# Attention values and key sums from one matmul, reciprocal on ScalarE, and another order of the first transfers

### Which function is being tuned?

```python
def attend(q, k, v, dist, valid, rel_bias):
    bias = rel_bias[:, jnp.clip(dist, -REL_CLIP, REL_CLIP) + REL_CLIP].astype(jnp.float32)
    s = jnp.einsum("bqhd,bkhd->bhqk", q, k, ...) * (A_HEAD_DIM ** -0.5) + bias
    ...
    p = jax.nn.softmax(s, axis=-1)
    return jnp.einsum("bhqk,bkhd->bqhd", p.astype(v.dtype), v)      # 8 heads of 64, band of 9 chunks of 64

def in_projection(x, norm_g, w_in, b_in):
    h = rms_norm(x, norm_g)
    z = jnp.einsum("btd,de->bte", h, w_in) + b_in                    # D_MODEL 1024, 6664 columns
    ...
# then an mLSTM branch (conv, SiLU, matrix memory) beside attend(), and
def merge_out(x, h_m, mz, h_a, az, gm, ga, w_bm, w_ba, w_out):
    u_m = jnp.einsum("btc,cd->btd", h_m * jax.nn.silu(mz), w_bm)
    u_a = jnp.einsum("btc,cd->btd", h_a * jax.nn.silu(az), w_ba)
    mix = jax.nn.sigmoid(gm) * u_m + jax.nn.sigmoid(ga) * u_a
    return x + jnp.einsum("btd,de->bte", mix, w_out)
```

### What does the change do?

The ones now stand in the weights: a key tile's values for two heads are stored as 64 values, 64 ones, 64 values, and one matmul with 128 output rows per head gives that head's values in one half of a bank and its sums in the other. pv has two matmuls where it had four. ScalarE takes the logarithm of the sums (two halves) and the exponential of its negative in a new step `a_rec`; VectorE multiplies in two halves. At the start the identity and the norm weights are transferred, then x; the other constants follow at the gate projection of the first tile, and the biases are loaded and exponentiated between the first pieces. The first two casts are issued at once and two are in flight at a time, with a semaphore each.

```diff
-                units.append(unit + ([(4, ("a_norm", T, r))] if i == len(ks) - 1 else []))
+                units.append(unit + ([(4, ("a_rec", T, r)), (4.5, ("a_norm", T, r))] if i == len(ks) - 1 else []))
         return staged(units)
     out = []
     for j in range(T.nsub):
         out += [[("cache", T, j, tk)] for tk in range(4)]
-        out += [[("score", T, j)], [("pv_s", T, j)], [("a_norm", T, j)], []]
+        out += [[("score", T, j)], [("pv_s", T, j)], [("a_rec", T, j), ("a_norm", T, j)], []]
...
-    out = interleave(x_steps(tiles[0])) + interleave(piece_steps(tiles[0], EARLY))
+    head = x_steps(tiles[0])
+    at = head.index([("gate_proj", tiles[0])])
+    out = interleave(head[:at + 1])
+    out += interleave(head[at + 1:] + [[("bias", tiles[0], u)] for u in range(3)], piece_steps(tiles[0], EARLY))
...
-        Vr = sb("Vr", [128, 2 * 4 * 512], BF16)
+        Vr = sb("Vr", [128, 2 * 4 * 4 * 192], BF16)
...
+        def values(slot, kt, h, n=128):
+            return Vp[0:n, slot, kt, h // 2, 64 * (h % 2):64 * (h % 2) + 128]
...
-                        take("X1", a_div, t, r)
-                    for bank in range(2):
-                        for hh in range(2):
-                            h = 2 * r + hh
-                            i = pe.i.matmul(pX[bank][HALF[hh], 128 * j0:128 * (j0 + n)],
-                                            lhsT=ones64[:] if bank else Vv[:, slot, kt, h * 64:(h + 1) * 64],
-                                            rhs=probs(k)[:, hh, :], start=first, stop=last, skip_group_check=True)
+                        take("X1", a_num, t, r)
+                    for hh in range(2):
+                        i = pe.i.matmul(pX[hh][:, 128 * j0:128 * (j0 + n)], lhsT=values(slot, kt, 2 * r + hh),
+                                        rhs=probs(k)[:, hh, :], start=first, stop=last, skip_group_check=True)
                     i.then_inc(*pv_part.up(t, r, k))
...
-            for hh in range(2):
-                act.wait_ge(stage_in, "relb", hh)
-                act.wait_ge(setup_v, "nrelc")
-                for h4 in range(4):
-                    h = hh * 4 + h4
-                    act.i.activation(out=stage[:, h4 * 256:(h4 + 1) * 256], in_=stage[:, h4 * 256:(h4 + 1) * 256],
-                                     func=AF.Exp, bias=nrelc[:, h:h + 1], scale=1.0).then_inc(*eb_exp.up(h))
-            act.wait_ge(stage_in, "s3")
-            for h in range(8):
-                act.i.activation(out=EBS3[:, h * 16:(h + 1) * 16], in_=stage[:, h * 16:(h + 1) * 16],
-                                 func=AF.Exp, bias=nrelc[:, h:h + 1], scale=1.0)
-                act.i.activation(out=EBSn[:, h * 16:(h + 1) * 16], in_=stage[0:16, 128 + h * 16:128 + (h + 1) * 16],
-                                 func=AF.Exp, bias=nrelc[0:16, h:h + 1], scale=1.0).then_inc(*eb_exp.up("s", h))
-            act.wait_ge(consts_in, "all")
...
+                elif name == "bias":
+                    u, = a
+                    act.wait_ge(setup_v, "nrelc")
+                    if u < 2:
+                        act.wait_ge(stage_in, "relb", u)
+                        for h4 in range(4):
+                            h = u * 4 + h4
+                            act.i.activation(out=stage[:, h4 * 256:(h4 + 1) * 256], in_=stage[:, h4 * 256:(h4 + 1) * 256],
+                                             func=AF.Exp, bias=nrelc[:, h:h + 1], scale=1.0).then_inc(*eb_exp.up(h))
+                    else:
+                        act.wait_ge(stage_in, "s3")
+                        for h in range(8):
+                            act.i.activation(out=EBS3[:, h * 16:(h + 1) * 16], in_=stage[:, h * 16:(h + 1) * 16],
+                                             func=AF.Exp, bias=nrelc[:, h:h + 1], scale=1.0)
+                            act.i.activation(out=EBSn[:, h * 16:(h + 1) * 16], in_=stage[0:16, 128 + h * 16:128 + (h + 1) * 16],
+                                             func=AF.Exp, bias=nrelc[0:16, h:h + 1], scale=1.0).then_inc(*eb_exp.up("s", h))
                 elif name == "gate_proj":
+                    act.wait_ge(consts_in, "all")
...
+                elif name == "a_rec":
+                    r, = a
+                    n = a_view(T, r)[0]
+                    act.wait_ge(pv_part, t, r, *((7,) if T.kind == "p" else ()))
+                    act.wait_free(a_free[t, r])
+                    for hh in range(2):
+                        i = act.i.activation(out=scr_a[HALF[hh], 0:n], in_=pX[hh][HALF[1 - hh], 0:n], func=AF.Ln)
+                    i.then_inc(*a_ln.up(t, r))
+                    act.wait_ge(a_ln, t, r)
+                    act.i.activation(out=scr_a[:, 0:n], in_=scr_a[:, 0:n], func=AF.Exp, scale=-1.0).then_inc(*a_div.up(t, r))
...
-            dve.wait_ge(consts_in, "all")
+            dve.wait_ge(head_in, "all")
+            def setup():
+                dve.wait_ge(consts_in, "all")
+                dve.i.tensor_copy(out=cmask[:], in_=stage[:, 0:128]).then_inc(*setup_v.up("cmask"))
...
+                elif name == "gate_proj" and not t:
+                    setup()
+                elif name == "bias" and a[0] < 2:
+                    for h4 in range(4):
+                        h = a[0] * 4 + h4
+                        dve.wait_ge(eb_exp, h)
+                        dve.i.tensor_tensor(out=EBMv[:, h, :, :], in0=v3(stage[:, h4 * 256:(h4 + 1) * 256], 2),
+                                            in1=vm[:, 1:3, :], op=ALU.mult).then_inc(*eb_done.up(h))
...
-                    dve.wait_ge(pv_part, t, r, *((7,) if T.kind == "p" else ()))
-                    dve.wait_free(a_free[t, r])
-                    n, out, num, gated = a_view(T, r)
-                    dve.i.reciprocal(out=scr_a[:, 0:n], in_=pX1[:, 0:n]).then_inc(*a_div.up(t, r))
+                    n = a_view(T, r)[0]
                     dve.wait_ge(a_div, t, r)
-                    dve.i.tensor_tensor(out=gated, in0=num, in1=gated, op=ALU.mult).then_inc(*a_num.up(t, r))
+                    for hh in range(2):
+                        i = dve.i.tensor_tensor(out=scr_a[HALF[hh], 0:n], in0=pX[hh][HALF[hh], 0:n], in1=scr_a[HALF[hh], 0:n], op=ALU.mult)
+                    i.then_inc(*a_num.up(t, r))
...
-            def cast(key, out, in_):
-                if casts:
-                    pool.wait_ge(cast_done, casts[-1])
-                casts.append(key)
-                pool.i.dma_start(out=out, in_=in_).then_inc(*cast_done.up(key))
+            def cast(pn):
+                c = len(casts) % NCAST
+                if len(casts) >= NCAST:
+                    pool.wait_ge(cast_done[c], casts[-NCAST])
+                casts.append(pn)
+                pool.i.dma_start(out=wscr[PIDX[pn]], in_=w_all[PIDX[pn]]).then_inc(*cast_done[c].up(pn))
+            pool.i.dma_start(out=wg[:], in_=w_g).then_inc(*wg_in.up("all"))
+            for pn in EARLY[:NCAST]:
+                cast(pn)
             pool.i.memset(ones4[:], 1.0).then_inc(*setup_p.up("ones4"))
             pool.i.memset(mhalf[:], -0.5).then_inc(*setup_p.up("mhalf"))
-            pool.i.memset(ones64[:], 1.0).then_inc(*setup_p.up("ones64"))
+            pool.i.memset(v3(Vr[:], 32)[:, :, 64:128], 1.0).then_inc(*setup_p.up("ones"))
             pool.i.memset(v3(vaug[:], 16)[:, :, 128:129], 1.0).then_inc(*setup_p.up("vaug"))
-            pool.wait_ge(consts_in, "all")
-            pool.wait_ge(setup_v, "cwh")
-            cast("wg", wg[:], w_g)
...
-            for out, in_ in [(ident_f[:], ident_d), (stage[:, 0:128], cmask_d), (stage[:, 128:256], blk_d),
-                             (stage[:, 256:640], vmask_d), (bfm[:], b_fm), (bg[:], b_g), (gx[:], gx_d), (cw[:], cw_d),
-                             (mg[:], mg_d), (gqk[:], gqk_d), (cb[:], cb_d), (btok[:], b_tm)]:
-                sp.i.dma_start(out=out, in_=in_).then_inc(*consts_in.up(consts_in.n))
-            sp.i.dma_start(out=relc[:], in_=relb_c).then_inc(*consts_in.up("all"))
-            sp.wait_ge(setup_v, "vmk")
-            sp.i.dma_start(out=stage[:, :], in_=relb_t[:, 0:1024]).then_inc(*stage_in.up("relb", 0))
-            sp.wait_ge(eb_done, 3)
-            sp.i.dma_start(out=stage[:, :], in_=relb_t[:, 1024:2048]).then_inc(*stage_in.up("relb", 1))
-            sp.wait_ge(eb_done, 7)
-            sp.i.dma_start(out=stage[:, 0:128], in_=relb_s3).then_inc(*stage_in.up("s3a"))
-            sp.i.dma_start(out=stage[0:16, 128:256], in_=relb_sn).then_inc(*stage_in.up("s3"))
+            sp.i.dma_start(out=ident_f[:], in_=ident_d).then_inc(*head_in.up("ident"))
+            sp.i.dma_start(out=gx[:], in_=gx_d).then_inc(*head_in.up("all"))
...
-                        sp.wait_ge(cast_done, pn)
+                        sp.wait_ge(cast_done[first_use.index(pn) % NCAST], pn)
...
+                if name == "gate_proj" and not t:
+                    for out, in_ in [(stage[:, 0:128], cmask_d), (stage[:, 128:256], blk_d), (stage[:, 256:640], vmask_d),
```

(94 more changed lines are left out.)

4 lines of the change are left out of this document (removed).

### Where does the old version spend its time?

The page is one execution under the profiler, slowest core; times in us unless marked ns, Lnnn a source line. Parts: engine busy times, 40 slices in busy tenths (PEclk is TensorE's granted clock), DMA queues, the critical chain, the costliest instruction groups (busy, mean ns, idle before and its releaser), DMA issues.

```text
span 1999.7 us, 27066 instructions; the slowest of 8 cores (1978.9 to 1999.7 us)
## 1 busy us (share of the span) xinstructions
PE 1473.9 (74%) x8032; PEld 669.9 (33%) x8032; DVE 969.1 (48%) x1775; ACT 774.8 (39%) x1615; POOL 304.8 (15%) x410
## 2 busy tenths in 40 slices
PE   0565576878888888766956667788878887878677
PEld 0222332333333333432423343333333333333223
DVE  2433483357534762256325444763475347723442
ACT  2325351265325642245213326432554255424331
POOL 1002112211131012000210021013111310131011
PEclk9978698998899899787976869899989988999779
DMA  2575158731244223332453353124412442134214
GB/s 85 116 162 153 54 127 168 218 120 64 85 158 161 83 85 121 115 112 104 148 172 138 116 194 129 64 89 174 159 64 85 158 158 85 69 132 158 90 43 147
DMA packets 56805, 243.08 MB, mean 122 GB/s; under 512 B 7436, under 2 KB 11316, under 8 KB 36536
## 3 DMA queue, kind: packets, MB, share of 16 engines
q1 hardware_dynamic: 55704, 223.45, 32.9%
q0 software_dynamic: 960, 17.90, 5.1%
HBM read 236.89 MB, written 40.17 MB: 139 GB/s over the span
## 4 chain that ended last, share of the span: by engine, by line
PE 35%; DVE 21%; DMA 16%; issue 12%; ACT 8%; POOL 5%; DVEq 1%; SPq 1%; ACTq 0%; POOLq 0%
DMA wscr<-w_all 7%; DVE sb_scr_a L1388 5%; PE ps_pB L700 4%; PE ps_pB L890 4%; PE ps_pA L890 3%; PE ps_pX L835 3%; DVE sb_cacc L1228 3%; DMA sb_ybuf<-x_p 3%; POOL sb_mixT L1529 3%; PE ps_pA L700 2%; PE ps_pTG L890 2%; PE ps_pB L718 2%; PE ps_pA L917 1%; DMA y_p<-sb_ybuf 1%; DVE sb_stage L1412 1%
## 5 line engine op out<-in xcount | busy, mean ns | idle before, releaser
L700 PE MATMUL ps_pB<-sb_hT,sb_wbuf 128*128 128x512 bf16 (+1 forms) x896 | 228.2, 404 | 10.6 <-DVE sb_scr_a L1266 3.7
L700 PE MATMUL ps_pA<-sb_hT,sb_wbuf 128*128 128x512 bf16 (+1 forms) x848 | 200.9, 382 | 23.5 <-DMA sb_wbuf<-wscr 19.4
L1228 DVE SCALAR_TENSOR_TENSOR sb_cacc<-sb_zbuf,sb_cw,sb_cacc 128x512 f32<-128x512 bf16 (+1 forms) x240 | 156.6, 661 | 46.1 <-ACT sb_zbuf L998 30.7
L835 PE MATMUL ps_pX<-sb_PT,sb_Vr 128*64 128x512 bf16 (+1 forms) x448 | 81.2, 351 | 70.2 <-DVE sb_scr_a L1390 51.4
L700 PEld LDWEIGHTS ps_pB<-sb_hT,sb_wbuf 128*128 128x128 bf16 x896 | 84.3, 108 | 120.3 <-issue 61.7
L1525 POOL TENSOR_TENSOR sb_haT<-sb_scr_a,sb_GA 128x512 bf16<-128x512 f32 (+1 forms) x34 | 41.6, 1223 | 509.9 <-DVE sb_scr_a L1390 509.9
L700 PEld LDWEIGHTS ps_pA<-sb_hT,sb_wbuf 128*128 128x128 bf16 x848 | 76.1, 103 | 122.8 <-issue 57.8
L1529 POOL TENSOR_TENSOR sb_mixT<-sb_stage 128x512 bf16<-128x512 f32 (+1 forms) x72 | 83.0, 1152 | 212.4 <-DVE sb_stage L1412 159.8
L890 PE MATMUL ps_pB<-sb_hT,sb_wbuf 128*128 128x512 bf16 (+1 forms) x424 | 105.9, 398 | 8.7 <-ACT sb_thg L1103 7.0
L1076 ACT ACTIVATE sb_PT<-ps_pSS 128x1024 bf16<-128x1024 f32 (+1 forms) x112 | 81.1, 724 | 75.7 <-PE ps_pSS L815 54.2
L1388 DVE RECIPROCAL sb_scr_a<-ps_pX 128x512 f32<-128x512 f32 (+1 forms) x34 | 108.3, 3185 | 1.2 <-PE ps_pX L835 0.9
(11 more groups left out here) (258 smaller groups left out, 2814.0 us busy)
## 6 DMA issues: line engine op xcount, KB each, us to landing
sb_wbuf<-wscr SPq DMA_DIRECT2D x153, 1024.0 KB, 4.9
wscr<-w_all POOLq DMA_DIRECT2D x17, 1024.0 KB, 11.8
sb_xin<-x_p SPq DMA_DIRECT2D x32, 512.0 KB, 5.8
sb_ybuf<-x_p SPq DMA_DIRECT2D x64, 256.0 KB, 5.4
y_p<-sb_ybuf SPq DMA_DIRECT2D x64, 256.0 KB, 3.9
v_p<-sb_scr_a SPq DMA_DIRECT2D x8, 256.0 KB, 2.2
k_p<-sb_scr_a SPq DMA_DIRECT2D x8, 256.0 KB, 2.1
sb_stage<-ck SPq DMA_DIRECT2D x8, 256.0 KB, 4.1
```

Of the source, the lines that this page charges most:

```text
L700: i = pe.i.matmul(pb[:, 0:NT], lhsT=wv8[ws][:, kc, c4 * 128:(c4 + 1) * 128], rhs=hTv[:, kc, 0:NT], start=(kc == 0), stop=(kc == 7))
L835: i = pe.i.matmul(pX[bank][HALF[hh], 128 * j0:128 * (j0 + n)], lhsT=ones64[:] if bank else Vv[:, slot, kt, h * 64:(h + 1) * 64], rhs=probs ...
L1228: i = dve.i.scalar_tensor_tensor(out=acc[:, c], in0=z, scalar=cw[:, 4 * ch + jt:4 * ch + jt + 1], in1=acc[:, c], op0=ALU.mult, op1=ALU.add)
```

### What were the times without the change?

| what | value |
|---|---|
| time, median of 3 runs | 2008.14 us (2003.99 to 2014.59) |
| profiled execution | 2001.24 us, span of the slowest core 1999.7 us |
| busy, share of the span | PE 74%, DVE 48%, ACT 39%, POOL 15% |
| mean granted TensorE clock of the eight cores | 0.861 to 0.873 |
| PE at L835 (pv), idle ahead of it | values 81.2 us busy, ones 75.9 us busy; 51.4 us idle until DVE L1390 in 20 waits |
| DVE reciprocal L1388 | x34, 108.3 us; 5% of the chain that ended last |
| PE at L700 and L718 idle until a weight load `sb_wbuf<-wscr` | 28.6 us (19.4, 5.5 and 3.7) in 6 waits, all before 150 us |
| ACT_TABLE_LOAD of ScalarE | x22, 1283 ns each: 10 at L1016, 9 at L1036, 3 elsewhere |
| `wscr<-w_all` on the chain | 7% of the span |
| windows of core 0 | 76 to 130 us: PE busy 35.77, DMA share 0.77; 250 to 310 us: PE 49.48, DVE 51.95, ACT 30.41; 1280 to 1420 us: PE 111.37, DVE 76.89, ACT 49.73 |

### Did it help?

The kernel now needs 0.69% more time.

The changed kernel takes 2021.2 us (median of 12 runs, 2013.85 to 2092.13) against 2008.08 us before (12 runs, 1999.69 to 2014.59): ratio 1.0069, 95% interval 1.0053 to 1.0084. It is 13 us slower, where 80 us less were forecast. The profiled execution has spans of 2003.3 to 2018.8 us and a mean granted clock of 0.861 to 0.867 on the eight cores.

The account below looks back on a forecast made before the run. The prediction took the start as bound by transfers following one another and the attention stretches as held by VectorE's queue. It summed 2008 - 45 (start) - 35 (attention) = 1928 us, range 1888 to 1968.

Parts of the forecast that it names:

- attention term: Nine tiles' attention stretches: 35 us gained, from the VectorE queue of which TensorE waits 51.4 us.
- shortens little by itself: Attention stretches, path from last pv to free banks: little shorter by itself; the gain is the queue on VectorE.
- the load's price: ScalarE, per pair of heads: up to two table loads of 1.28 us each, for logarithm and hyperbolic tangent.
- rival: Table loads and logarithms, 144 us on ScalarE, hold up score exponentials and TensorE: about 2040 us; chance of slower 0.03.
- The relief: Attention stretches: VectorE, 87% busy in the first, loses 85 us of work, shortening its queue; 35 us gained.
- The start term: Kernel start: x first and two pieces cast already save 45 us.
- 22 us until the gate projection: Start: with x first the gate projection comes about 22 us earlier, 25 us less some contention with two casts.
- 20 more until the first piece: Start: first piece runs right behind the gate projection, no longer waiting for a scan and cast; another 20 us.
- The following casts keep up at least as well with two in flight: Start, after the first two pieces: later casts arrive no worse with two in flight; no separate size given.
- TensorE gains next to nothing by the stacked matmuls: Attention stretches, pv: a pair of 64-row matmuls takes 0.21 us; two of 128 rows need the same 0.43 us.
- VectorE's relief: Attention stretches: 32 reciprocals of 3.35 us go against one more multiplication of 0.69 us; 85 us off VectorE.

### Why was the prediction wrong?

The forecast was 2008 - 45 - 35 = 1928 us: 45 us from the new start, 35 us from the new attention steps. The kernel takes 2021.2. Both terms failed, each for its own reason. With the new start alone the kernel takes 2009.75 us (ratio to the kernel before 0.9997), with the new attention steps alone 2022.24 us (1.0076); together the two ratios give the 1.0069 of the whole change, nearly.

- **The main cause of the slowdown is that the logarithm makes ScalarE load tables.** The kernel's other functions of the attention stretches, exponential and hyperbolic tangent, shared one table; the logarithm needs another. There are 90 loads of 1.283 us where there were 22, so 68 more for 34 pairs of heads: one ahead of the logarithm and, in number, one behind it for the next tangent. With the logarithm replaced by an exponential of the same size, and so no further table, the kernel takes 1981.99 us (ratio 0.9861), about 42 us less by the ratios, and TensorE waits 44.3 us for the banks of pv instead of 73.5. The Trainium skill, page "ScalarE: Activation LUTs", section "Table sets: the hidden batching unit", states that exp and tanh are in one set and that ln is with exp in another; the counts in these traces agree.
- **The step of the attention term that failed** was that the path from the last pv to free banks "shortens little by itself", so that the relief of VectorE's queue decides, for 35 us. The path grew. Median over all pairs of heads and cores, from the end of the last pv matmul to the end of the last multiplication: 5.65 us before, 6.89 in the changed kernel, 5.73 without the loads. The load ahead of the logarithm stands in that path: the logarithm starts 3.64 us after the last pv, the exponential in its place 2.35 us after it. TensorE's wait for the banks rose from 51.4 to 73.5 us. The prediction had the load's price, but booked it as a rival with a chance of 0.03 and not in the sum. It had 144 us on ScalarE for 32 pairs and 144.1 were measured for 34, so the size was right and the match to the digit is chance. The rival's own path was another one: it let the loads hold up the exponentials of the scores, and TensorE's waits for those are 6.2 us in all before and 7.8 us in the changed kernel.
- **The relief was worth near what was counted, but not where it was counted.** Without the loads the kernel is 1.4%, or 27 us, faster than the one with the new start alone (0.9861 against 0.9997), where 35 were counted. Of TensorE's wait for the banks, from which the 35 were taken, only 7 us went (51.6 to 44.3).
- **The start term, 45 us, came to nothing.** It was counted as 22 us until the gate projection and 20 more until the first piece. x was issued 25 us earlier, but beside two casts one of its transfers took 25 us instead of 5.8, so that the gate projection came 6 us earlier and the first piece 21. Then three things took that away.
  - "The following casts keep up at least as well with two in flight" was true of the casts and false of what counts, the loads that TensorE waits for. In the first 160 us a load of 1 MB of weights takes 19.7 us beside two casts against 7.3 beside one; the second piece's took 46 us, and the lead fell from 21 to 3 us. With one cast in flight and all else as changed the kernel takes 2002.77 us (0.9983).
  - The prediction did not price the moved biases at all. Their exponentials stand between the first pieces in ScalarE's order and wait for a transfer, 19.5 us in one go, with TensorE behind them for 19.2 us. With two casts and the biases fetched ahead of need the kernel takes 2010.49 us (0.9992), with one cast and the biases so fetched 1987.86 us (0.988). The latter has a lead of 33 us at the third tile; that much this start was worth with these losses gone, where 45 had been counted.
  - The lead shrinks by 8 us more between the first attention stretch and the third tile with two casts (-2.8 to +5.2 us), and not at all with one (-17.2 to -17.9 us). A weight load issued at 307.6 us beside two casts takes 37 us there, and TensorE waits 18.1 us for it; with one cast in flight the loads of that time take 13 us at most.
- **Right was** that TensorE gains next to nothing by the stacked matmuls. 896 matmuls of pv took 109.4 us of the engine before (time in which at least one runs, median of the cores), 448 take 106.6 us now: the pairs of 64 rows ran at once, and one matmul of 128 rows takes the time of such a pair. The Trainium skill, page "TensorEngine Tiling (Array Packing)", section "When to Use Tiling", names weights of 64 columns or fewer as a case for two tiles side by side; the trace of before agrees. Without the logarithm's loads the same 448 take 99.5 us, and 83% of them start at the full granted clock where 76% do in the changed kernel, so the loads cost TensorE some granted clock besides the waits. Right was also VectorE's relief: 85 us counted, 81.7 measured.
- **The last attention stretch** loses 7 us of the 20 alone, over four of the 34 pairs. It is the same wait for the banks: 12.3 us in it where it was 5.4, and 8.4 without the loads. **Open:** where all of the 27 us of relief arose. The 7 us of shorter waits for the banks and 10 us of shorter pv matmuls (110.0 us with the new start alone, 99.5 without the logarithm) make 17 of them.

### What carries over to other kernels?

Before work is moved to ScalarE, list the functions that run around it and count the table loads that the new one brings, at both of its sides; price them on the path, not by the share of busy time. When a start is reordered, follow each transfer that an in-order engine will wait for, from issue to landing, and ask what runs beside it: bulk transfers that are put in flight early slow the ones that are needed first. A step that waits for a transfer must not stand between steps that keep TensorE busy, unless the transfer is issued long before.

### What did the runs show of the hardware?

- A second cast in flight slowed the hardware queue far more than it sped up the casts. The same nine casts of the first 160 us (576 packets, 9.51 MB) had 50.9% of the 16 engines with two in flight and 37.0% with one. A cast took 19.1 us to land instead of 13.0, and the ninth landed at 129.7 us instead of 136.1; a 1 MB weight load took 19.7 us instead of 7.3, one of them 46. The casts' bytes travelled in packets of 32 KB, those of the weight loads in packets of 8 KB. The Trainium skill, page "DMA: Bandwidth & Descriptors", section "Queues, rings and completion order", says that an engine takes turns between its queues by whole packets. That agrees with what was seen, the queue of the large packets getting the larger share, but no run here varied the packets.
- A table load costs its 1.283 us on the path and little more: the logarithm started 1.29 us later after the last pv matmul than the exponential that replaced it (3.64 against 2.35 us, medians).
- From the start of the first of them, logarithm (or the exponential in its place), exponential and two multiplications of 64 x 512 take 3.41 us (median) with the loads and without; the reciprocal and one multiplication of 128 x 512 took 4.15 us.
